# Five norms whose square sums are folded on VectorE before TensorE adds them up, and a recurrence group with its stages further apart

**Profile.** One profiled execution on the slowest core, in us unless ns is written; L12 is line 12 of the kernel. 1 busy time (PEld: TensorE's weight loads), 2 busy tenths in 40 slices (PEclk: granted clock), 3 DMA queues, 4 the chain that ended last, 5 costly groups with the idle time before them and its releaser, 6 DMA issues.

```text
span 1941.8 us, 34522 instructions
## 1 busy us (share of the span) xinstructions
PE 1918.9 (99%) x15122; PEld 1847.8 (95%) x15122; DVE 1163.2 (60%) x1372; ACT 964.0 (50%) x1211; POOL 0.2 (0%) x4
## 2 busy tenths in 40 slices
PE   8999999999999999999999999999999999999997
PEld 8999999999999999999999999999988889998886
DVE  6777766765866756555555555675544445555544
ACT  6777755554444544444444445465543445444442
POOL 0000000000000000000000000000000000000000
PEclk9999999999999999999999999899999999999999
DMA  7566565555544665666665656466655566665553
GB/s 268 175 194 189 184 209 169 185 187 187 174 153 150 187 200 192 195 195 195 189 197 181 207 194 196 145 209 179 194 187 193 193 191 194 194 196 194 189 192 130
DMA packets 191606, 365.62 MB, mean 188 GB/s; under 512 B 11320, under 2 KB 17760, under 8 KB 191328
## 3 DMA queue, kind: packets, MB, share of 16 engines
q1 hardware_dynamic: 189728, 360.59, 58.4%
q10 hardware_dynamic: 1728, 2.83, 0.5%
HBM read 361.27 MB, written 2.11 MB: 187 GB/s over the span
## 4 chain that ended last, share of the span: by engine, by line
PE 98%; DVE 1%; ACT 0%; issue 0%; DMA 0%; DVEq 0%; ACTq 0%
PE acc L1858 92%; PE misc L1858 5%; ACT w_hi L809 0%; DVE w_lo L1268 0%; DMA vec<-in_vec 0%; PE misc L2147 0%; PE misc L2124 0%; DVE y L1718 0%; DVE hs L1395 0%; ACT u_hi L817 0%; DVE tmp L1718 0%; DVE y L1673 0%; DVE tmp L1405 0%; ACT t_buf L911 0%; ACT a_buf L906 0%
## 5 line engine op out<-in xcount | busy, mean ns | idle before, releaser
L1268 DVE TENSOR_TENSOR w_lo<-stage,w_hi 128x1024 fp32r<-128x1024 f32 (+1 forms) x681 | 828.0, 1220 | 694.4 <-ACT w_hi L809 694.0
L809 ACT ACTIVATE w_hi<-stage 128x1024 fp32r<-128x1024 f32 (+1 forms) x681 | 715.6, 1057 | 789.9 <-PE acc L1858 757.0
L1858 PE MATMUL acc<-u_hi,w_hi 128*128 128x256 f32 x3056 | 851.6, 279 | 9.9 <-DVE w_lo L1268 7.2
L1858 PE MATMUL acc<-u_lo,w_hi 128*128 128x256 f32 x3056 | 848.0, 277 | 0.0
L1858 PE MATMUL acc<-u_hi,w_lo 128*128 128x256 f32 x3056 | 847.9, 277 | 0.0
L1858 PEld LDWEIGHTS acc<-u_hi,w_hi 128*128 128x128 f32 x3056 | 575.4, 188 | 13.8 <-DVE w_lo L1268 7.2
L1858 PEld LDWEIGHTS acc<-u_hi,w_lo 128*128 128x128 f32 x3056 | 576.7, 189 | 0.0
L1858 PEld LDWEIGHTS acc<-u_lo,w_hi 128*128 128x128 f32 x3056 | 575.8, 188 | 0.1
L1858 PE MATMUL acc<-w_hi,hid_lo 128*128 128x512 f32 x512 | 201.7, 394 | 0.0
L1858 PE MATMUL acc<-w_lo,hid_hi 128*128 128x512 f32 x512 | 200.7, 392 | 0.0
L1858 PE MATMUL acc<-w_hi,hid_hi 128*128 128x512 f32 x512 | 198.7, 388 | 0.0
(11 more groups left out here) (245 smaller groups left out, 2080.5 us busy)
## 6 DMA issues: line engine op xcount, KB each, us to landing
stage<-in_w_up SPq DMA_DIRECT2D x128, 512.0 KB, 3.8
stage<-in_w_down SPq DMA_DIRECT2D x128, 512.0 KB, 3.5
stage<-in_w_in SPq DMA_DIRECT2D x104, 512.0 KB, 3.4
stage<-in_w_gate SPq DMA_DIRECT2D x96, 512.0 KB, 3.8
stage<-in_a_in SPq DMA_DIRECT2D x63, 512.0 KB, 4.1
stage<-in_w_branch SPq DMA_DIRECT2D x48, 512.0 KB, 4.5
stage<-in_a_out SPq DMA_DIRECT2D x32, 512.0 KB, 4.4
stage<-in_ple_gate SPq DMA_DIRECT2D x32, 512.0 KB, 4.4
```

The lines of the kernel that those rows point to most:

```text
L809: e.activation(w_hi[:, buf, a:b], stage[:, slot, a:b], ACT.Copy).then_inc(w_hi_made.up(n, h), 1)
L1268: e.tensor_tensor(w_lo[:, buf, a:b], stage[:, slot, a:b], as32(w_hi[:, buf, a:b]), ALU.subtract).then_inc(w_lo_made.up(n, h), 1)
L1858: return e.matmul(o_, lhs, rhs, start=start, stop=stop, skip_group_check=True)
```

**Starting point.**

- measured: 1939.29 us median (1936.08 to 1940.17)
- profiled execution: 1944.09 us, span 1941.8 us
- granted TensorE clock, mean: 0.994
- busy: TensorE, VectorE, ScalarE: 99%, 60%, 50%
- chain that ended last: TensorE 98%, VectorE 1%
- adding one buffer of squares, VectorE 128x512: median 0.686 us
- writing the diagonal matrix, VectorE 128x256: median 0.424 us
- inverting the roots, VectorE 128x2: median 0.165 us
- ScalarE square of 128x512 ahead of "out": 0.60 us

**Computes.**

```python
def rmsnorm(x, g):
    y = x * rsqrt(mean(x * x, axis=-1, keepdims=True) + 1e-6)
    return y * g

# first block
u = rmsnorm(x, norm_pre)                        # norm "0"
xb, gate = split(u @ a_w_in)
xc = causal_conv(xb) + conv_b                   # four taps
r, i = sigmoid(xc @ w_r + b_r), sigmoid(xc @ w_i + b_i)
log_a = -8 * r * softplus(-lam)
h = scan(a=exp(log_a), b=sqrt(-expm1(2 * log_a)) * (i * xc))   # the recurrence
y = (h * silu(gate)) @ a_w_out
x = x + rmsnorm(y, norm_post)                   # norm "1"
x = x + sigmoid(x @ ple_w_gate) * (p @ ple_w_proj)
# second block
h = rmsnorm(x, g0)                              # norm "2"
mixed = (gated sum of pool, conv and attention branches of h) @ w_out
x = x + rmsnorm(mixed, g1)                      # norm "out"
m = square(relu(rmsnorm(x, g2) @ w_up)) @ w_down          # norm "3"
x = x + rmsnorm(m, g3)
```

**Change tried.** VectorE now also adds the two last buffers of "1" and "out" into `squares`, and then folds its two halves of 256 tokens into one. TensorE makes two sum products per norm (one per token tile), and the row comes from two products of the column of inverse roots, repeated over 128 columns by its access pattern, with the identity; the diagonal matrix is gone. For the last recurrence group the stages stand at 1, 2, 3, 5 and 7 steps behind its gate instead of 1 to 5, and the two `gated` stages 9 and 10 steps behind instead of 6 and 7.

```diff
+    p.at(10, "fold", "0")
     p.at(11, "sums", "0")
...
         for n, stage in enumerate(("decays", "tanhs", "one_less", "root_m", "scans")):
-            p.at(step + n + 1, stage, c)
+            p.at(step + (n + 1 if c < 3 else (1, 2, 3, 5, 7)[n]), stage, c)
...
-            p.at(step + (11, 11, 13, 6)[c] + b, "gated", 2 * c + b)
+            p.at(step + (11, 11, 13, 9)[c] + b, "gated", 2 * c + b)
...
     elif name == "y_last" and args[1] == "1":
-        p.at(step + 1, "y_sums", "1")
-        p.at(step + 1, "cols", "1")
-        p.at(step + 2, "y_row", "1")
+        p.at(step + 1, "sums", "1")
...
         if c == 3:
+            p.at(step + 6, "fold", "2")
             p.at(step + 7, "sums", "2")
...
     elif name == "sums":
-        p.at(step + 1, "cols", args[0])
-        p.at(step + 2, "row", args[0])
+        later = 0 if args[0] == "1" else 1
+        p.at(step + later, "cols", args[0])
+        p.at(step + 1 + later, "row", args[0])
...
+        p.at(step + KT + 2, "fold", "3")
         p.at(step + KT + 3, "sums", "3")
...
# VectorE
+            def fold(key):
+                if key in ("1", "out"):
+                    for b in range(2):
+                        e.wait_ge(squared.sem, squared.at("last", key, b))
+                        if b:
+                            e.wait_ge(own.sem, own.n)
+                        else:
+                            e.wait_ge(summed.sem, summed.raised)
+                        e.tensor_tensor(squares[:, :], squares[:, :], tmp[2 + b][:, :], ALU.add).then_inc(own.up(), 1)
+                    e.wait_ge(own.sem, own.n)
+                else:
+                    e.wait_ge(summed.sem, summed.raised)
+                e.tensor_tensor(squares[:, 0:T], squares[:, 0:T], squares[:, T:2 * T], ALU.add).then_inc(folded.up(key), 1)
...
             def cols(key):
                 e.wait_ge(root_made.sem, root_made.at(key))
-                e.reciprocal(rstd_col[:, :], rstd_col[:, :]).then_inc(own.up(), 1)
-                e.wait_ge(own.sem, own.n)
-                e.tensor_tensor(rstd_diag[:, :, :], c_of("ident").unsqueeze(1).broadcast_to([P, TOK_TILES, P]),
-                                rstd_col[:, :].unsqueeze(2).broadcast_to([P, TOK_TILES, P]), ALU.mult
-                                ).then_inc(diag_made.up(key), 1)
+                e.reciprocal(rstd_col[:, :], rstd_col[:, :]).then_inc(inverted.up(key), 1)
...
                     elif name == "y_last":
+                        fold(args[1])
                         if args[1] == "out":
                             cols(args[1])
...
# TensorE
             def sums(key):
+                bank = 1 if key in ("1", "out") else 0
...
-                square_sums(0, squares, True, True).then_inc(sums_made.up(key), 1)
+                e.wait_ge(folded.sem, folded.at(key))
+                for t_ in range(TOK_TILES):
+                    ins = matmul(misc[bank][:, T + t_:T + t_ + 1], squares[:, t_ * P:(t_ + 1) * P], ones[:, 0:1],
+                                 t_ == 0, True)
+                ins.then_inc(sums_made.up(key), 1)
...
             def row(key):
-                e.wait_ge(diag_made.sem, diag_made.at(key))
                 bank = 1 if key in ("1", "out") else 0
-                matmul(misc[bank][:, 0:T], ones[:, :], flat(rstd_diag[:, :, :]), True, True).then_inc(row_made.up(key), 1)
-
-            def y_sums(phase):
-                e.wait_ge(summed.sem, summed.at(phase, 2, 1))
-                if phase == "1":
-                    e.wait_ge(r_gated.sem, r_gated.at(3))
-                square_sums(1, squares, True, False)
-                for b in range(2):
-                    e.wait_ge(squared.sem, squared.at("last", phase, b))
-                    ins = square_sums(1, tmp[2 + b], False, b == 1)
-                ins.then_inc(sums_made.up(phase), 1)
+                e.wait_ge(inverted.sem, inverted.at(key))
+                for t_ in range(TOK_TILES):
+                    ins = matmul(misc[bank][:, t_ * P:(t_ + 1) * P], rstd_col[:, t_:t_ + 1].broadcast_to([P, P]),
+                                 c_of("ident"), t_ == 0, True)
+                ins.then_inc(row_made.up(key), 1)
```

More of the change, by code:

```diff
@@ L529, in build @@
         chunk_sums = fixed("chunk_sums", [P, D // CHUNK, TOK_TILES])
-        rstd_diag = fixed("rstd_diag", [P, TOK_TILES, P])
         squares = fixed("squares", [P, 2 * T])
@@ L637, in build @@
         evac_a = Signal(sem("evac_a"), evacuations(("y", "y_last", "pp", "ple", "kv", "pool_out", "down"), ()))
+        folded = Signal(sem("folded"), norms)
         sums_made = Signal(sem("sums_made"), norms)
         root_made = Signal(sem("root_made"), norms + [("end", t_) for t_ in range(TOK_TILES)])
-        diag_made = Signal(sem("diag_made"), norms)
+        inverted = Signal(sem("inverted"), norms)
         row_made = Signal(sem("row_made"), norms)
@@ L861, in row @@
             def row(key):
+                if key == "1":
+                    return
                 e.wait_ge(row_made.sem, row_made.at(key))
@@ L1748, in vector_program @@
                         add_squares(("0", *args), args[0] == 0)
+                    elif name == "fold":
+                        fold(*args)
                     elif name == "cols":
@@ L2046, in sums @@
                     e.wait_ge(cst_loaded, 16)
-                    e.wait_ge(summed.sem, summed.at("0", KT // 2 - 1))
-                elif key == "2":
+                elif key in ("1", "2"):
                     e.wait_ge(r_gated.sem, r_gated.at(3))
-                    e.wait_ge(summed.sem, summed.at("2", 3, 1))
-                else:
-                    e.wait_ge(summed.sem, summed.at("3", KT // 2 - 1))
-                square_sums(0, squares, True, True).then_inc(sums_made.up(key), 1)
+                e.wait_ge(folded.sem, folded.at(key))
[3 more added lines that the diff above has]
+                ins.then_inc(sums_made.up(key), 1)
             def row(key):
-                e.wait_ge(diag_made.sem, diag_made.at(key))
                 bank = 1 if key in ("1", "out") else 0
-                matmul(misc[bank][:, 0:T], ones[:, :], flat(rstd_diag[:, :, :]), True, True).then_inc(row_made.up(key), 1)
-            def y_sums(phase):
-                e.wait_ge(summed.sem, summed.at(phase, 2, 1))
-                if phase == "1":
-                    e.wait_ge(r_gated.sem, r_gated.at(3))
-                square_sums(1, squares, True, False)
-                for b in range(2):
-                    e.wait_ge(squared.sem, squared.at("last", phase, b))
-                    ins = square_sums(1, tmp[2 + b], False, b == 1)
-                ins.then_inc(sums_made.up(phase), 1)
+                e.wait_ge(inverted.sem, inverted.at(key))
[3 more added lines that the diff above has]
+                ins.then_inc(row_made.up(key), 1)
             def bias_rev():
@@ L2158, in tensor_program @@
                         row(*args)
[L2159 to L2166, removed]
+                    elif name == "y_last" and args[1] == "out":
+                        sums("out")
+                        row("out")
                     elif name == "bias_rev":
```

**Predicted.** The prediction took TensorE, busy 99% of the span, to bound the kernel. Savings of 1.2, 2.2, 1.7, 0.8 and 1.3 us sum to 7.2 us, taking 1939.3 to 1932.1 us, range 1928.5 to 1936.0.

**After the run.** The kernel needs nearly the same time, 0.37% less.

The changed kernel took 1930.51 us (1929.42 to 1932.99, five runs) against 1939.29 us (1936.08 to 1942.82, five runs): a ratio of 0.9963 with a 95% interval of 0.9952 to 0.9975. In a second comparison it took 1930.60 us against 1938.91 us (ratio 0.9952, 0.9937 to 0.9967). The profiled execution of the changed kernel took 1932.99 us.

A forecast was written before the change was run, and what follows sets the result against it.

The forecast's parts named there:

- Fewer sum pieces at "0", "2" and "3": At these three norms the fold on VectorE leaves 4 of 8 pieces: 0.39 us saved each, 1.2 us together.
- Fewer sum pieces at "1": At norm "1", 4 of 24 sum pieces remain, the 24 taken at about 2.6 us: 2.2 us saved.
- The clock at "1": Behind norm "1"'s 24 pieces the clock falls for some 4 us; with 4 pieces no fall: 1.7 us saved.
- Norm "out": On the path at "out": last square, add, fold and 4 pieces, without the diagonal; about 0.8 us saved.
- The recurrence: At the last recurrence group, three short waits for weight splits go when its stages are spread out: 1.3 us saved.
- the way to a slower kernel that the prediction had named: At "out" TensorE idles 1.8 us earlier, clock stays low longer, late a_out tiles stall: some 7 us lost, 1940 us.

**Why the prediction came out in range, and which of its terms missed.**

The forecast was 1932.1 us, 7.2 us less than before; measured were 1930.51 us against 1939.29 us and, in a repeat, 1930.60 us against 1938.91 us. The direction and the main place were right. The main cause is TensorE work taken out of the norms: with the norms alone changed the kernel took 1933.09 us against 1937.42 us, 4.3 us less; with the recurrence alone changed, 1936.15 us, 1.3 us less and not clear of noise.

TensorE adds a norm's squares up with one-column products, and the rows show each of them as two pieces. Norms "0", "2" and "3" had 8 pieces, "1" and "out" had 24; all have 4 now. Below, the first pair of profiles is that of the first comparison (spans 1941.8 and 1931.1 us), the second pair that of the repeat (1933.4 and 1928.1 us), and the kernel before has a third profile (1934.0 us).

- **Fewer sum pieces at "0", "2" and "3", priced at 0.39 us each: right at two of the three.** In the first pair the sums at "0" went from 0.78 to 0.34 us with the row unchanged at 0.43 and 0.44 us, and norm "2" gained the same 0.4 us. The stretch with norm "3" went from 23.64 to 23.20 us there, but the second and third profiles of the kernel before have 23.33 us, and with the 48 products ahead of it the stretch is no longer than after the change (29.03 and 29.09 us). So the gain at "3" shows in one pair of profiles and not in the other.
- **Fewer sum pieces at "1", priced at 2.2 us: right.** In executions with the clock at full speed on both sides, the stretch from the sums to the row went from 5.94 to 3.72 us, 2.2 us less. Putting ten idle one-column products back in front of the four pieces brought it to 5.95 us. The prediction took the 24 pieces at 2.6 us; the two rows that it names run from 301.48 to 304.25 us, which is 2.8 us and would have given 2.3 us.
- **The clock at "1", priced at 1.7 us: the step that failed.** The prediction took the half clock behind 24 one-column pieces from one profile and charged it to every execution. Two further profiles of the kernel before, and two of other kernels with 24 pieces, show the clock at full speed there. That a long burst of such pieces makes the clock fall is shown: with 44 pieces in a row it fell, with 84 it fell for far longer (20.65 us for a stretch of 12.4 us), with 4 never in four profiles. That the 24 pieces were the cause in the one profile of five that has the fall follows from this by argument. The fall costs 7.47 - 5.94 = 1.5 us in an execution that has it, one of three profiled here. The Trainium skill, page "TensorE: Matmul & The Clock Gate", Part 1, says that the gate follows how busy TensorE has recently been, and that with one and the same kernel the moment of the rise at its start differs from run to run. A difference from run to run is what these profiles show for the fall, where the 24-piece burst was met with and without one; but by their rows TensorE was busy without a gap ahead of it (2.00 of 2 us), so the busy share of the rows does not foretell the fall, and the measurement decides.
- **Norm "out", priced at 0.8 us: right in kind, a little too large.** From the last tile to the first product behind the norm it went from 7.46 to 6.89 us in the first pair and from 7.07 to 6.83 us in the second. Up to the end of the 336 products behind it, which covers the whole time at half clock, it went from 49.35 to 48.66 us and from 47.95 to 47.42 us: 0.5 to 0.7 us. The square, add, fold and four pieces took 2.47 us where the 24 pieces took 2.59 us; what was won is the diagonal matrix, 0.43 us with its hand-over. The clock fell there as before, as foreseen, and stayed low no longer: 0.50 from 1217 to 1225 us before, from 1207 to 1215 us after. So the way to a slower kernel that the prediction had named, a longer stay at the low clock and late tiles that stall, did not come.
- **The recurrence, priced at 1.3 us for three short waits that a wider spread of the stages removes: right cause.** The idle time went (25.00 us busy of 25 instead of 23.66), and the stretch fell from 34.86 to 32.65 us, 2.2 us, more than the idle time. An idle interval in the rows starts only when the last product has ended, 0.28 us after its start, while products otherwise follow each other every 0.11 us; by this estimate three waits hide another 0.5 us. In both pairs 336 products ahead of that stretch took 0.5 us longer after the change (38.86 instead of 38.31 us in the first). Such slower products occur without the new steps too: the third profile of the kernel before and that with the norms alone changed have the old ones, and hold only 332 and 331 products between 182 and 220 us, where the first two of the kernel before have 336. In those two the stretch measures 1.7 us more than after the change. Either way some 1.7 us are gained in the profiles.
- **What the sum left out: the spread between executions.** In the second pair, both at full clock at "1", the terms are 0.4 and 0.4 at "0" and "2", nothing at "3", 2.2 at "1", 0.5 at "out" and 1.7 for the recurrence, together 5.2 us, and the spans differ by 5.3 us. The medians differ by 8.2 to 8.8 us. What makes up these last 3 us is open. One profile of the kernel before had, besides the half clock, 984 untouched products behind norm "1" spaced 117.8 ns apart instead of 113.4 ns (115.89 and 111.54 us), together 5.9 us. But of its later runs only 3 of 31, 3 of 13 and 3 of 10 took more than 1941 us, and so few do not carry a median. The median itself lay 1.8 to 3.5 us above the fastest run, against 1.1 and 0.8 us with the changed kernel, and no execution near the median of the kernel before was profiled. Nor is it shown that the burst of one-column pieces makes executions slow: with the norms alone changed one run of ten took 1941.98 us, the wide spacing also came behind products issued two by two without a fall of the clock, and the changed kernel's first profile has it too, behind norm "0" (240 products in 28.27 us, 27.21 us in its second). The parts were also timed in another session than the whole, with the kernel before at 1937.42 us there.

So the total landed near the forecast in part by luck: 1.7 us charged for a fall of the clock that most profiles do not have stood in the place of some 3 us that no term names.

**What to carry to other kernels.**

Where TensorE bounds the kernel, one-column products for a sum across partitions are dear for what they compute: each piece took 0.1 us here (24 in 2.59 us), and many in a row can cost the clock. Add up on an engine with time to spare first, and leave TensorE as few of them as the layout allows. Before pricing a row, compare the profiled execution's own time with the median: here it was 5 us over it, and rows that looked like a property of the kernel, the half clock and the wide spacing behind norm "1", were those of one execution in three.

**What the hardware showed that I had not expected.**

- A TensorE that counts as busy without a gap can lose its clock: with 84 one-column pieces in a row the granted clock fell to half (1.2 GHz) within the burst and stayed there beyond its end, while the rows between 302 and 316 us show TensorE busy all the time. This is one execution, as is that with 44 pieces.
- At a granted clock of 1.00, products of 256 columns came in two spacings, 113.4 and 117.8 ns (984 products in 111.54 or 115.89 us), each held for tens to over a hundred microseconds. One kernel can have either at the same place from one execution to the next: behind norm "1" in the kernel before, behind norm "0" in the changed one. With ten one-column products set two by two behind five tiles ahead of norm "1" the wide one came (115.90 us), with all ten together it did not (111.54 us) in the profiled execution; what chooses between them stayed open. The Trainium skill, page "TensorE: Matmul & The Clock Gate", "Back-to-back issue gap", gives N / 2.4 + 2.5 ns for an isolated product and says that in a stream of weight loads and products, as here, both set the spacing. The formula makes 109 ns for 256 columns, an estimate; both measured spacings lie above it, and the measurement decides here.
